# Opening and late loads of an eight-core hybrid block: split casts of the second kv weight piece, filler transposes, mask and rope loads moved in the queue, a fifth late weight place

**Trace summary.** How to read it: one execution, slowest core, us unless ns; L and a number is a source line. 1 busy time by engine, 2 the same in 40 slices (tenths; PEclk the granted TensorE clock), 3 DMA queues, 4 the chain that set the end, 5 groups by cost and what they waited for, 6 DMA issues and landing times.

```text
span 456.4 us, 5349 instructions; the slowest of 8 cores (451.6 to 456.4 us)
## 1 busy us (share of the span) xinstructions
PE 423.5 (93%) x2070; PEld 336.7 (74%) x2070; DVE 301.8 (66%) x299; ACT 283.7 (62%) x391; POOL 166.6 (37%) x109
## 2 busy tenths in 40 slices
PE   1787999999989999999988999899999999999986
PEld 1246777778869888887867986686888888868764
DVE  0345553789884299479767544479765655998985
ACT  2456997467564584461789945779735650977650
POOL 2000002172697339336045710449658690000000
PEclk9998999999999999999999999999999999999999
DMA  7989555045757103512683564584475576999931
GB/s 187 344 263 349 170 199 199 31 137 230 257 216 243 54 0 111 203 55 64 221 307 105 180 219 176 206 277 161 147 233 171 148 291 205 318 341 337 352 152 46
DMA packets 18191, 90.21 MB, mean 198 GB/s; under 512 B 2411, under 2 KB 3947, under 8 KB 9206
## 3 DMA queue, kind: packets, MB, share of 16 engines
q1 hardware_dynamic: 16992, 89.08, 56.8%
q10 hardware_dynamic: 1174, 0.79, 0.7%
HBM read 87.24 MB, written 2.62 MB: 197 GB/s over the span
## 4 chain that ended last, share of the span: by engine, by line
PE 66%; DVE 14%; ACT 10%; DMA 5%; issue 4%; SPq 0%; ACTq 0%; DVEq 0%
PE ps L1702 48%; PE ps L2045 11%; DMA w_raw<-stream_dram 5%; DVE w_lo L1215 5%; PE ps L1714 4%; ACT w_hi L771 4%; PE ps L1753 1%; DVE p_lo L1596 1%; ACT soft L1066 1%; DVE own_raw L1283 1%; DVE w_lo L1221 1%; DVE opT_raw L1575 1%; DVE opT_raw L1566 1%; DVE xs L1285 1%; ACT v_hi L1060 0%
## 5 line engine op out<-in xcount | busy, mean ns | idle before, releaser
L771 ACT CAST w_hi<-w_raw 128x2048 fp32r<-128x2048 f32 x56 | 106.4, 1910 | 14.5 <-PE ps L1702 7.4
L1215 DVE TENSOR_TENSOR w_lo<-w_raw,w_hi 128x2048 fp32r<-128x2048 f32 x43 | 108.3, 2538 | 7.4 <-ACT w_hi L771 7.3
L678 POOL TENSOR_TENSOR w_lo<-w_raw,w_hi 128x2048 fp32r<-128x2048 f32 x13 | 62.1, 4776 | 124.3 <-ACT w_hi L771 124.3
L1702 PE MATMUL ps<-w_hi,own_hi 128*128 128x512 f32 x120 | 48.7, 406 | 3.0 <-DVE w_lo L1215 1.4
L1702 PE MATMUL ps<-w_lo,own_hi 128*128 128x512 f32 x120 | 46.9, 391 | 0.0
L1702 PE MATMUL ps<-w_hi,own_lo 128*128 128x512 f32 x120 | 46.8, 390 | 0.0
L754 POOL TENSOR_TENSOR hn_lo<-hn_raw,hn_hi 128x512 fp32r<-128x512 f32 x20 | 33.6, 1700 | 24.8 <-ACT hn_hi L1131 24.8
L1702 PE MATMUL ps<-w_hi,hx_hi 128*128 128x512 f32 x80 | 34.2, 427 | 3.7 <-DVE w_lo L1221 2.3
L1702 PE MATMUL ps<-w_hi,hx_lo 128*128 128x512 f32 x80 | 32.9, 412 | 0.0
L1702 PE MATMUL ps<-w_lo,hx_hi 128*128 128x512 f32 x80 | 32.7, 409 | 0.0
L1702 PE MATMUL ps<-qp_hi,hx_hi 128*128 128x512 f32 (+1 forms) x88 | 32.6, 371 | 0.0
(11 more groups left out here) (254 smaller groups left out, 988.3 us busy)
## 6 DMA issues: line engine op xcount, KB each, us to landing
w_raw<-stream_dram SPq DMA_DIRECT2D x62, 1024.0 KB, 6.8
ada<-ada_dram SPq DMA_DIRECT2D x8, 1024.0 KB, 18.1
xh<-tokens_dram SPq DMA_DIRECT2D x10, 512.0 KB, 6.5
hn_raw<-tokens_dram SPq DMA_DIRECT2D x16, 256.0 KB, 3.6
c_rows<-xh SPq DMA_DIRECT2D x2, 512.0 KB, 3.5
cT_rows<-xh SPq DMA_DIRECT2D x2, 512.0 KB, 4.6
xs<-cT_rows SPq DMA_DIRECT2D x2, 512.0 KB, 4.6
hn_raw<-c_rows SPq DMA_DIRECT2D x4, 256.0 KB, 5.8
```

Of the source, the lines that this page charges most:

```text
L678: pool.tensor_tensor(w[SLOT[n]][1][:], w_raw(n), w_high(n).bitcast(F32), ALU.subtract).then_inc(w_lo_pool, 1)
L771: act.copy(w_high(n), w_raw(n)).then_inc(w_hi, 1)
L1215: dve.tensor_tensor(w[SLOT[n]][1][:], w_raw(n), w_high(n).bitcast(F32), ALU.subtract).then_inc(w_lo_dve, 1)
L1702: ins = pe.matmul(out, stat[a], mov[b], start=start and k == 0 and i == 0, stop=stop and k == len(terms) - 1 and i == 2)
```

**Old kernel.**

| what | value |
|---|---|
| time, median of 3 runs | 458.27 us (457.6 to 458.53) |
| the profiled execution, its time | 458.17 us |
| span of the slowest core (core 6) | 456.4 us |
| spans of all cores | 451.6 to 456.4 us |
| busy: PE, PEld, DVE, ACT, POOL | 93%, 74%, 66%, 62%, 37% |
| PE busy in 10 to 20, 20 to 30, 30 to 40 us | 5.99, 8.09, 7.66 us |
| share of the 16 DMA engines busy in the same stretches | 1.01, 0.95, 0.91 |
| PE busy in 400 to 410, 410 to 420, 420 to 430, 430 to 440 us | 8.88, 10.00, 9.36, 8.66 us |
| DMA share in the same stretches | 1.01, 0.99, 0.99, 0.77 |
| DMA share 440 us to the end | 0.08 |

**Task.**

```python
def adaln_params(cvec, w_ada, b_ada):
    mod = jax.nn.silu(cvec) @ w_ada + b_ada
    return split_cols(mod, (D_MODEL, D_MODEL, D_MODEL))
...
    hx = rms_norm(x, norm_w) * (1 + scale[:, None]) + shift[:, None]
    hc = rms_norm(ctx, norm_w) * (1 + scale_c) + shift_c
    log_gamma = jnp.log1p(-jnp.exp2(ret_log2_decay.astype(jnp.float32)))
    px = hx @ w_in
    ret_k, ret_v, att_k, att_v, ret_q, ret_g, att_q, att_g, mg_ret, mg_att = split_cols(px, IN_SPLITS)
...
    y_ret = retention_branch(ret_q, kx, vx, ret_g, log_gamma, ctx_states)
...
    y_att = gqa_block_attention(qxa, k_all, v_all) * jax.nn.silu(att_g)
    out = merge_branches(y_ret, y_att, mg_ret, mg_att, w_o_ret, w_o_att, w_out)
    x_new = x + gate[:, None] * out
```

**Modification.** A tenth place for weights (9) is laid over the memory of the core's own tile (`own`), used once, by piece `N_WV`, from the end of the last use of `own` (unit `T + 2`) on; the other late pieces each move one place on. SyncE's queue now carries the distance table and the slot table, between the two halves of adaLN block 3, and the pick matrix, rope rows and q/k norm weights, behind the fourth tile load; ScalarE's queue issued them at its start before. The casts and subtractions of kv piece `N_KV + 1` are interleaved by halves with those of the second halves of tiles 1 and 2, and one of two context masks is made ahead of them. TensorE gets 24 more transposes of the identity into a free bank of PSUM (`keep_busy`), and the load of the core's own tokens for the residual goes behind all weight pieces.

```diff
--- before.py
+++ after.py
@@ -74,8 +74,8 @@
 
 
 
-SLOTS = 9
-LATE_FROM = {4: 4, 7: 4, 5: 8, 8: 8}
+SLOTS = 10
+LATE_FROM = {9: 2, 4: 4, 7: 4, 5: 8, 8: 8}
 KV_SLOTS, RQ_SLOTS = (6, 0), (2, 1, 3, 2)
 
 
@@ -231,10 +231,12 @@
         with ExitStack() as a:
             b_scale = sb(a, "b_scale", [2, D])
             b_shift = sb(a, "b_shift", [P, D])
+        with ExitStack() as a:
+            late_own = raw_lo(a, "w9", [P, HALF])
         own_hi = sb(held, "own_hi", [P, KT, P], F32R)
         own_raw, own_lo = raw_lo(held, "own", [P, KT, P])
         own = [own_hi, own_lo]
-        w, ada_w = {}, []
+        w, ada_w = {9: (None, late_own[1], late_own[0])}, []
         for s in range(3):
             ada_w.append(ada_over(held, s))
             w[s] = slot(held, f"w{s}")
@@ -352,10 +354,10 @@
             return w[SLOT[n]][2][:]
 
         def w_in_of(n):
-            return w_in[6 if SLOT[n] == 8 else SLOT[n]]
+            return ada_in[0] if SLOT[n] == 9 else w_in[6 if SLOT[n] == 8 else SLOT[n]]
 
         def loads_of(n):
-            return LOAD_NO[n] + (2 if SLOT[n] == 8 else 1)
+            return LOAD_NO[n] + (2 if SLOT[n] in (8, 9) else 1)
 
         def w_high(n):
             return w[HI_SLOT[n]][0][:]
@@ -400,7 +402,7 @@
         brow_in, nw_in, norms_in = sem("brow_in"), sem("nw_in"), sem("norms_in")
 
         lg_act, lg_dve, slot_lg, mask_exp, mask_done = (sem(n) for n in ("lg_act", "lg_dve", "slot_lg", "mask_exp", "mask_done"))
-        w_in, w_lo_pool, w_lo_dve = sems("w_in", SLOTS - 1), sem("w_lo_pool"), sem("w_lo_dve")
+        w_in, w_lo_pool, w_lo_dve = sems("w_in", 8), sem("w_lo_pool"), sem("w_lo_dve")
         w_hi, w_used, kvw_hi, kvw_lo, kvw_free = sem("w_hi"), sem("w_used"), sem("kvw_hi"), sem("kvw_lo"), sem("kvw_free")
         c_spilled = sems("c_spilled", CT)
         x_in, rope_in_s = sems("x_in", 3), sems("rope_in", 2)
@@ -538,14 +540,16 @@
         def _(sp):
             sp.dma_start(vec_cols[:], vec_in).then_inc(first_in, 16)
 
-            def load_ada(n):
-                for i in range(2):
+            def load_ada(n, halves=range(2)):
+                for i in halves:
                     at = slice(4 * i, 4 * i + 4)
                     sp.dma_start(ada_block(n)[:, at, :], ada[n][:, at, :]).then_inc(ada_in[2 * n + i], 16)
 
             def load_w(n):
                 name = STREAM[n][0]
-                if SLOT[n] in LATE_FROM and PREV[n] is None:
+                if SLOT[n] == 9 and PREV[n] is None:
+                    wait_used(sp, N_RG + 2 * RG_SIDES - 1)
+                elif SLOT[n] in LATE_FROM and PREV[n] is None:
                     sp.wait_ge(op_unit, T + LATE_FROM[SLOT[n]])
                 elif n == N_KV + 1:
                     sp.wait_ge(ada_used, ADA_SEQ.index(2) + 1)
@@ -581,10 +585,17 @@
             load_ada(2)
             load_w(N_KV)
             load_x(1)
-            load_ada(3)
+            load_ada(3, [0])
+            for dst, src in ((slot_tab[:], slots_in), (dist[:], dist_in)):
+                sp.dma_start(dst, src).then_inc(small_in, 16)
+            load_ada(3, [1])
             load_w(N_KV + 1)
             load_x(2)
             load_x(3)
+            for dst, src in ((pick[:], pick_in), (rope_own[:], rope_in[0]),
+                             (qk_norm[:, 0, :], q_norm_w[0].partition_broadcast(P)),
+                             (qk_norm[:, 1, :], k_norm_w[0].partition_broadcast(P))):
+                sp.dma_start(dst, src).then_inc(norms_in, 16)
             load_ada(0)
             load_x(4)
             sp.wait_ge(ada_used, ADA_SEQ.index(3) + 1)
@@ -650,11 +661,12 @@
                     load_hn(m + HN)
                 if m in SIDE_AT and SIDE_AT[m] + 3 < N_WV:
                     load_w(SIDE_AT[m] + 3)
-            for n in range(N_WV, NS):
+                if m == T + LATE_FROM[9]:
+                    load_w(N_WV)
+            for n in range(N_WV + 1, NS):
                 load_w(n)
-                if n == N_WV + 6:
-                    sp.wait_ge(op_unit, UNITS)
-                    sp.dma_start(x_own[:], tokens[0]).then_inc(x_own_in, 16)
+            sp.wait_ge(op_unit, UNITS)
+            sp.dma_start(x_own[:], tokens[0]).then_inc(x_own_in, 16)
             for ch in range(2):
                 sp.wait_ge(res_done, ch + 1)
                 sp.dma_start(out[:, ch * W:(ch + 1) * W], res[:, ch * W:(ch + 1) * W]).then_inc(stored, 16)
@@ -782,17 +794,11 @@
             for j in range(P // COLS):
                 act.dma_start(nw_wide[COLS * j:COLS * j + 2, :], norm_w[0].partition_broadcast(2)).then_inc(nw_in, 16)
             act.dma_start(b_scale[0:1, :], b_ada[0:1, D:2 * D]).then_inc(brow_in, 16)
-            for dst, src in ((slot_tab[:], slots_in), (dist[:], dist_in)):
-                act.dma_start(dst, src).then_inc(small_in, 16)
             act.wait_ge(zeroed, 5)
             act.dma_start(b_shift[0:2, :], b_ada[0, 0:D].partition_broadcast(2)).then_inc(norms_in, 16)
             act.wait_ge(first_in, 48)
             act.activation(vec_cols[:], vec_cols[:], ACT.Silu).then_inc(vec_ready, 1)
             act.wait_ge(zeroed, 4)
-            for dst, src in ((pick[:], pick_in), (rope_own[:], rope_in[0]),
-                             (qk_norm[:, 0, :], q_norm_w[0].partition_broadcast(P)),
-                             (qk_norm[:, 1, :], k_norm_w[0].partition_broadcast(P))):
-                act.dma_start(dst, src).then_inc(norms_in, 16)
             act.wait_ge(vec_ready, 1)
             act.copy(c_wide[:, :, 0:2], vec_cols[:].rearrange("p (v k) -> p k v", k=KT)).then_inc(c_wide_done, 1)
 
@@ -870,11 +876,11 @@
             act.wait_ge(slot_lg, 1)
             mask_heads(mask_of(0), 0, lambda h: log_gamma[:, 0, h:h + 1], None)
             mask_heads(mask_b[:, 0, :], 1, lambda h: log_gamma[:, 1, h:h + 1], None)
+            mask_slot(mask_of(XT), XT - 1)
             for i in range(2):
+                hi_kvw(N_KV + 1, i)
                 high_x(i, 1)
-            for half in range(2):
-                hi_kvw(N_KV + 1, half)
-            mask_ctx(0)
+            mask_slot(mask_b[:, 1, :], XT - 1 + CT)
 
             def query(ch):
                 wait_used(act, N_RQ + 2 * ch + 1)
@@ -1177,10 +1183,11 @@
             high_late(3, 4, 5)
             squares_y(0)
             root_y(0)
+            high_late(6)
             squares_y(1)
             root_y(1)
             high_y(0)
-            high_late(6, 7, 8)
+            high_late(7, 8)
             squares_y(2)
             high_late(9)
             root_y(2)
@@ -1352,12 +1359,12 @@
             mask_logs()
             ada_sum(1)
             ada_col(1)
-            for i in range(2):
-                raw_x(i, 1)
-            for i in range(2):
-                low_x(i, 1)
-            for half in range(2):
-                lo_kvw(N_KV + 1, half)
+            raw_x(0, 1)
+            lo_kvw(N_KV + 1, 0)
+            low_x(0, 1)
+            raw_x(1, 1)
+            lo_kvw(N_KV + 1, 1)
+            low_x(1, 1)
             def low_rq(ch):
                 dve.wait_ge(rqT_hi, ch + 1)
                 dve.tensor_tensor(flat(rqT[1][:, 4 * ch:4 * ch + 4, :]), ps[:, 2 + ch, :],
@@ -1737,6 +1744,10 @@
                 turn([turned_x(i)[:, k, :] for k in range(KT)],
                      [xh[j % 3][:, k * P:(k + 1) * P] for k in range(KT)]).then_inc(x_turned, 1)
 
+            def keep_busy(n):
+
+                turn([ps[:, 5, 0:P]] * n, [ident[:]] * n)
+
             def ada_rows(m):
 
                 n = ADA_SEQ[m]
@@ -1752,6 +1763,8 @@
                     g = k % 4
                     ins = pe.matmul(ps[COLS * g:COLS * (g + 1), bank, :], c_wide[:, k, :], ada_block(n)[:, k, :],
                                     start=k < 4, stop=k >= 4 and (g > 0 or n < 2))
+                    if m == 0 and k == 3:
+                        keep_busy(8)
                 if n >= 2:
                     pe.wait_ge(brow_in, 16)
                     ins = pe.matmul(ps[0:COLS, bank, :], inj[:], b_scale[:, (n - 2) * W:(n - 1) * W], start=False, stop=True)
@@ -1797,8 +1810,11 @@
 
             turn_x(0)
             ada_rows(0)
+            keep_busy(6)
             ada_cols(0)
+            keep_busy(6)
             turn_x(1)
+            keep_busy(4)
             kv_half(0, 0)
             ada_rows(1)
             kv_quarter(1, 0, 0)
```

**Estimate beforehand.** It took the opening, a chain in which TensorE waits, and late weights at the DMA-bound end as limits. Opening 5.7 us plus end 1.5 us gave 7.2, less a tenth 6.5: 451.8 us, between 448.5 and 455.8.

**Outcome.** The kernel now needs 1.3% less time.

The changed kernel takes 451.98 us (median of 4 runs, 450.9 to 452.6) beside 458.34 us of the kernel before in the same comparison. The ratio is 0.9865, 95% interval 0.9851 to 0.988: 6.2 us less by the ratio.

The account below looks back on a forecast made before the run.

Parts of the forecast that it names:

- a tenth taken off: Whole sum: 7.2 us cut by a tenth to 6.5 us, since another core may end last.
- the wait before the second half: Opening, second kv half: split casts let TensorE start earlier, so 1.5 us of its 2.34 us wait goes.
- the slow pace behind it: Opening, behind the gap: 10 instructions in 3.20 us at 1.2 GHz run at 2.4 GHz instead, 1.2 us.
- The fillers: Opening: transposes keep TensorE active; 2.5 us in first kv half, 0.5 us in first adaLN block, less 1 us cost.
- The large term: First kv half: 12 matmuls, 0.45 us each, reach the fast pace of 0.23 us; 12 x 0.21 is 2.5 us.
- The small loads: Opening: off ScalarE's queue, they leave the DMA engines to the first weights; first kv piece lands earlier, 1 us.
- 5.7 us for the opening: Opening: four gains, together 6.7 us, less 1 us for fillers that end later than the load they bridge.
- The end: End, DMA engines full: earlier megabyte and own tokens behind the weights take about 1.5 of 3.1 us waits.
- The other side: Opening: loads set it, tables delay the second half, 24 slow fillers add to the path: 459.8 us; slower 0.06.

**Why the prediction was right in its sum, and where its terms were off.**

The prediction was 451.8 us and the kernel took 451.98. The mechanisms that it named were all at work, but the closeness of the sum is luck: two terms were off in opposite directions, the prediction added terms that in part share one gain, and a tenth taken off for another reason made up for some of that.

**Main cause.** TensorE starts the second half of the first two tiles' key and value projection 4.4 us earlier (33.6 in place of 38.0 us on the median core), and all later work moves with it, since TensorE waits for only 8 to 9 of the 330 us from 50 to 380 us, before and after alike. Three edits in the opening do this: the new order of casts, the small loads moved to the other queue, and the fillers. Undoing the three together, with the end left as changed, brought the time back to 457.4 us, ratio to the kernel before 0.9966 against 0.9865 of the whole change: the opening is 4.6 of the 6.2 us. The other 1.6 us are the end's. Each of these is known to about 1 us.

**The order of the casts was the largest part, as said.** The prediction put 1.5 us on the wait before the second half and 1.2 us on the slow pace behind it, 2.7 together. Undoing only the order cost 3.1 us: on the median core 1.8 us more from adaLN block 3 to the second half, and 1.1 us more from there to the end's first weight. With only the order undone the piece had landed by 30.5 us on every core, yet ScalarE, idle for 3 to 4.5 us meanwhile, cast it behind the tiles' halves, from 32.5 to 34.8 us on; then TensorE waited 2.3 us for its low parts on all eight. The slow stretch at granted clock 0.50 (1.2 GHz) behind that wait is gone after: the same stretch shows 1.00 (2.4 GHz). The 1.2 us came out, but the stretch that was shown gives only 0.9: 10 instructions at 0.23 us each are 2.3 us in place of 3.20.

**The fillers were mis-sized.** The prediction put 3 us on them (2.5 for the first 12 matmuls, 0.5 for the adaLN block) and took 1 us off for their cost, 2 us net. Leaving them out cost 0.9 us, known to about 1 us, and 1.5 us at the last matmul of the median core. The large term was the wrong one. The 12 matmuls at the slow pace were read on one core, where they took 4.9 us from first to last start; on three of the eight cores of the kernel before they took 2.6 us already, so the median core, at 4.1, had 1.5 us to win and not 2.5. And the fillers end before VectorE has the first low part ready: TensorE still waits 1.1 to 2.1 us, so a filler's gain in the adaLN block (its end comes 0.8 us earlier, more than the 0.5 said) is down to 0.4 us at the first kv matmul.

Behind that wait one of the eight cores went through 9 of the 12 matmuls at a granted clock of 0.55; three cores that waited as long or longer (1.9 to 2.1 us) did not. That fillers change the pace is shown all the same: in the four kernels without them 23 of 32 cores took more than 3 us for the 12 matmuls, in the four with them 4 of 32. The granted clock that the profile shows for this half in the kernel before is 1.00, so it is the distance between starts that shows the slow pace there. The cost of the fillers shows as 0.6 us at the second half of adaLN block 2, and that block's end comes earlier all the same.

**The small loads were mis-sized the other way.** The prediction counted 1 us, at the landing of the first kv piece. Putting only them back cost 2.4 us, of which 0.7 us show at the first kv matmul. The rest is the landing of the second kv piece, which the prediction did not name: with the small loads back it takes 16.1 us from issue to landing on the median core, with them moved 12.8, and its cast waits for it on seven of eight cores, up to 5.3 us. From 25 to 30 us, on one core, ScalarE's queue sent 161 packets of 0.07 MB in all beside 160 packets of SyncE's queue, and SyncE's moved 1.15 MB where it moves 1.65 alone. In the old order of casts this landing was not what came last, and there the same move of the loads gave 1.4 us. So the two edits need each other: with the old loads the new order runs into the landing, with the new loads the old order leaves the landed piece lying. The timelines show this; the two times (2.4 and 1.4, each known to about 1 us) alone would not. Which of the moved loads does it, the tables or the pick matrix with the norm weights, was not tried.

**The parts were added up as if they were independent.** The prediction's 5.7 us for the opening is a plain sum. The three parts undone one at a time add up to 6.4 us, and undone together they give 4.6, a difference that is known to nearly 2 us. So where the prediction had 5.7 us, the whole opening measured 4.6.

**The end was nearly as said.** The prediction took 1.5 us of 3.1 us of waits. With four late places, the own tokens' load and the order of the late casts back, the time rose by 1.8 us; with only the end changed, it fell by 1.6 us. On the slowest core the waits for low parts fell from 3.1 to 2.2 us (2.2 also with only the end changed, 3.1 again with only the end undone), and from the first late weight to the last matmul the median core takes 62.1 us in place of 63.0. A megabyte fetched from unit 12 on and the 0.5 MB put behind the weights were not tried apart.

**The other side** (loads set the opening, and the fillers come on top of it) was half true: where the small loads stay on their own queue and the casts have the new order, the landing does set the second half. The change had moved them, so it did not come about. The fillers did not come on top: the adaLN block that holds them ends 0.8 us earlier with them.

**The tenth taken off** (0.7 us) because another core may end last has no such loss behind it: in the profiled executions the last matmul of the median core moved by 6.1 us and the span of the slowest core by 7.3, and the time fell by 6.2 by the ratio. That it brought the sum closer to the measured time is luck.

**What to carry to other kernels.**

Before a stage is reordered, ask of each operand when it has landed and when it is first touched: casting a weight earlier gains only if its load is there, and clearing the way for a load gains only if something asks for it; here the same move of loads brought 2.4 us beside the new order of casts and 1.4 us beside the old one. When parts of a change serve the same wait, undo them together as well as one by one: here they add up to 6.4 us and give 4.6. Count the packets of small loads on a second queue and not only their bytes, and look for them long after they were issued. A pace read on one core is worth a look at all cores before it is multiplied: here three of eight already had it.

**What the runs showed of the hardware.**

The small loads that ScalarE's queue issued in the first 10 us were still being served at 25 to 30 us, packet by packet in equal number with the megabyte loads of the other queue, while the throughput was 244 GB/s in place of 333 and the share of busy DMA engines 0.85 in place of 0.99 (core 6). From 14 to 21 us the same two queues also sent equal numbers of packets (325 and 324), with 333 GB/s in all, against 320 in the changed kernel; there the small loads took their share of the big ones' without a loss of the total. A 1 MB load issued at 17.2 us landed 16.1 us later beside them and 12.8 us later without them.

With the old order of casts the 12 matmuls of the second kv half showed a mean granted clock of 0.61 to 0.79 on 26 of 32 cores of four kernels and took up to 4.2 us; with the new order and the small loads moved they showed 1.00 on all 24 cores of three kernels and took 3.0 us, a pause of a quarter of a microsecond between the two tiles included.

The pace of a short stretch behind a wait of 1 to 2 us differs from core to core in one execution of one program. In the changed kernel seven cores did the first 12 kv matmuls in 2.6 us and one in 4.2; without fillers two did them in 2.6 and six in 4.0 to 4.9. The slow core of the changed kernel had waited 1.8 us, and two of the fast ones 2.1. What decides it on a single core stays open.
